# Gates of the last two heads in the keys' tile, earlier loads for the output product, last down products after the last up ones

**Profiler page.** The page is one execution under the profiler, slowest core; times in us unless marked ns, Lnnn a source line. Parts: engine busy times, 40 slices in busy tenths (PEclk is TensorE's granted clock), DMA queues, the critical chain, the costliest instruction groups (busy, mean ns, idle before and its releaser), DMA issues.

```text
span 3018.3 us, 37922 instructions
## 1 busy us (share of the span) xinstructions
PE 2734.8 (91%) x15764; PEld 2135.5 (71%) x15764; DVE 1714.4 (57%) x2639; ACT 1172.5 (39%) x1837; POOL 80.1 (3%) x142
## 2 busy tenths in 40 slices
PE   5999998978888879888999999996989999999994
PEld 3787776855676754467888888874457888888883
DVE  3214236776788762645565565652355766767775
ACT  5213224564666650434465555641131222222122
POOL 0000001000000000000000000000000000000000
PEclk8999999989999998989999999997999999999998
DMA  5232222046010104200001110103011111111111
GB/s 227 83 111 99 84 73 103 29 140 209 22 36 15 64 10 160 82 21 29 29 29 36 43 36 29 36 29 139 1 49 42 42 56 49 56 49 42 42 35 56
DMA packets 52154, 190.33 MB, mean 63 GB/s; under 512 B 5776, under 2 KB 6160, under 8 KB 51984
## 3 DMA queue, kind: packets, MB, share of 16 engines
q1 hardware_dynamic: 44640, 161.18, 15.3%
q0 software_dynamic: 7344, 26.74, 2.2%
HBM read 156.96 MB, written 30.93 MB: 62 GB/s over the span
## 4 chain that ended last, share of the span: by engine, by line
PE 78%; DVE 12%; ACT 4%; issue 2%; DMA 1%; POOL 0%; POOLq 0%; SPq 0%; DVEq 0%; ACTq 0%
PE bank L430 76%; DVE z L1428 1%; PE bank L1060 1%; PE bank L1210 1%; DVE states_hi L2471 1%; DMA w<-w_ada 1%; PE bank L2193 1%; DVE z L1434 1%; DVE rows L2471 1%; DVE w_r L2370 0%; DVE z L1419 0%; ACT z L1612 0%; DVE tb L1371 0%; DVE h_high L1749 0%; ACT z L1610 0%
## 5 line engine op out<-in xcount | busy, mean ns | idle before, releaser
L430 PE MATMUL bank<-X_r,wp 128*128 128x512 f32 x1408 | 434.0, 389 | 0.0
L430 PEld LDWEIGHTS bank<-X_r,wp 128*128 128x128 f32 x1408 | 264.7, 188 | 55.3
L430 PE MATMUL bank<-hT_low,wp 128*128 128x512 f32 x704 | 274.8, 390 | 1.4 <-DVE hT_low L2813 1.4
L430 PE MATMUL bank<-h_low_r,wh 128*128 128x512 f32 x640 | 254.5, 398 | 8.7 <-DVE w_r L2370 5.8
L430 PE MATMUL bank<-wd,fa 128*128 128x512 f32 x1056 | 249.9, 397 | 10.1 <-issue 9.0
L430 PE MATMUL bank<-h_high_r,w_r 128*128 128x512 f32 x640 | 250.9, 392 | 0.0
L430 PE MATMUL bank<-h_high_r,wh 128*128 128x512 f32 x640 | 250.6, 392 | 0.0
L430 PEld LDWEIGHTS bank<-wd,fa 128*128 128x128 f32 x1056 | 198.9, 189 | 59.4 <-issue 9.4
L1747 DVE TENSOR_TENSOR prod<-bank,rows 128x512 f32<-128x512 f32 x208 | 142.3, 684 | 135.6 <-PE bank L430 135.6
L430 PE MATMUL bank<-h_low,w 128*128 128x512 f32 x528 | 210.7, 399 | 4.4 <-DVE w_r L1259 4.4
L430 PE MATMUL bank<-h_high,w_r 128*128 128x512 f32 x528 | 208.4, 395 | 0.0
(11 more groups left out here) (432 smaller groups left out, 5116.4 us busy)
## 6 DMA issues: line engine op xcount, KB each, us to landing
w<-w_ada SPq DMA_DIRECT2D x60, 512.0 KB, 5.3
w<-w_up SPq DMA_DIRECT2D x44, 512.0 KB, 3.8
w<-w_hg SPq DMA_DIRECT2D x40, 512.0 KB, 3.2
w<-w_in SPq DMA_DIRECT2D x33, 512.0 KB, 3.3
ahead_kept<-ahead POOLq DMA_DIRECT2D x29, 512.0 KB, 3.4
w<-w_down SPq DMA_DIRECT2D x22, 512.0 KB, 3.2
raw<-ahead_kept SPq DMA_DIRECT2D x9, 512.0 KB, 4.0
mixT<-mix_kept SPq DMA_DIRECT2D x8, 512.0 KB, 8.0
```

The lines of the kernel that those rows point to most:

```text
L430: return t.e.matmul(o, lhsT, rhs, start=start, stop=stop, skip_group_check=True)
```

**Old kernel.**

- runs: 3014.02, 3020.3, 4252.1 us; median 3020.3
- profiled execution: 3020.46 us; span 3018.3 us; mean granted TensorE clock 0.959
- TensorE busy: 2734.8 us (91%)
- VectorE busy: 1714.4 us (57%)
- ScalarE busy: 1172.5 us (39%)
- chain that ended last: 78% TensorE, 12% VectorE, 4% ScalarE

**Task.**

```python
# HGRN2 mixer, 8 heads of 128, over 256 context tokens and then 1024 latent tokens, in both directions
q, zf_fwd, zf_bwd, v, g = jnp.split(h @ w_in, 5, axis=-1)
q = heads(jax.nn.silu(q))
f = lb[d] + (1.0 - lb[d]) * jax.nn.sigmoid(zf)      # logf = log f, k = 1 - f
...
scores = jnp.where(mask, jnp.einsum('bhnik,bhnjk->bhnij', qe, ke), 0.0)   # chunks of 64
o_intra = jnp.einsum('bhnij,bhnjv->bhniv', scores, v)
o_inter = jnp.einsum('bhnik,bhnkv->bhniv', q * jnp.exp(b), s_start)
...
o = rmsnorm_2(o_fwd + o_bwd, g_gain)                # per head
y = (o * jax.nn.silu(g)) @ w_out
lat = lat + g1 * y
# feed-forward, 2816 channels, with a centred depthwise convolution over three positions
u = dwconv(modulate(rmsnorm_2(lat, norm_g), sh2, sc2) @ w_up, conv_w, conv_b)
gate, val = jnp.split(u, 2, axis=-1)
lat = lat + g2 * ((jax.nn.silu(gate) * val) @ w_down)
out = rmsnorm_2(lat, final_g)
```

**Change tried.** It has three parts.

1. For heads 6 and 7 `gate_steps` now begins with the gates: they need only the head's backward scores `("score", h, 1)`, and go into the tile k, which nothing reads after the scores (`gate_in`); the squares and the norm follow, in qe as before. The offsets of the two gate streams change from 0 and -300 to 30 and -100.
2. `hgo_sync` takes the kept heads 3 to 5 first, then three weight tiles; the other four weight tiles when head 6's outputs are in their banks; the kept heads 0 to 2 when head 6 is gated; the fourth ring tile; and only the residual rows wait for `phase_done`. The gate row is formed after `k == 6`.
3. In the feed-forward the gate row is multiplied into the down weights (`dscale`, VectorE, before ScalarE rounds them), and `residual_vector` gives way to one addition per bank. The tenth group of down products moves behind the last up products, with the last two `dscale` ahead of it and the last two `dsplit` after its third row tile; the last block's activation and the last two down weights get tiles in `hT_low`, which is free after the last up product. The final scaling of a row tile comes after the additions of the next.

```diff
         def gate_steps(part):
             for h in range(part, 8, 2):
+                if h >= 6:
+                    yield ("need", ("score", h, 1))
+                    yield ("ws", "g", h)
+                    for t in range(NB):
+                        yield from hg_halves("g", h, t)
                 yield ("need", ("o", h, 1))
                 yield ("osq", h)
                 yield ("osum", h)
                 yield ("onorm", h)
-                yield ("ws", "g", h)
-                for t in range(NB):
-                    yield from hg_halves("g", h, t)
+                if h < 6:
+                    yield ("ws", "g", h)
+                    for t in range(NB):
+                        yield from hg_halves("g", h, t)
                 yield ("gate", h)
...
-            (channel_steps(), 380), (recurrence_steps(0), 80), (recurrence_steps(1), 0), (gate_steps(0), 0),
-            (gate_steps(1), -300), (projection_steps(0), 220), (projection_steps(1), 50))
+            (channel_steps(), 380), (recurrence_steps(0), 80), (recurrence_steps(1), 0), (gate_steps(0), 30),
+            (gate_steps(1), -100), (projection_steps(0), 220), (projection_steps(1), 50))
...
                 elif kind == "g":
-                    a.wait_ge(o_norm, on_vector["onorm", h] + 1)
+                    if h >= 6:
+                        a.wait_ge(*q_full("score", h, 1, 1))
+                    else:
+                        a.wait_ge(o_norm, on_vector["onorm", h] + 1)
...
         def hgo_sync(s):
-            send(s, ("hgo", RING - 1))
             s.wait_ge(*Q.full(first3["cf", 6, 1]))
             s.wait_ge(*Q.full(first3["cf", 7, 1]))
             for h in range(3, 6):
                 s.wait_ge(kept_from[h % 2], 32 + 16 * (h // 2 + 1))
                 s.e.dma_start(mix[h], mix_dram[h]).then_inc(ld_mix, 16)
-            s.wait_ge(phase_done, 8)
+            send(s, ("hgo", RING - 2))
+
+            for g in range(NB):
+                s.wait_ge(*Q.full(first3["o", 6, 1, g]))
             for i, h in enumerate(HEADS[RING:]):
                 s.e.dma_start(hw[i], w_hgo[h]).then_inc(ld_ow[i], 16)
+            s.wait_ge(hg_out[0], 4)
+            for i, h in enumerate(HEADS[RING:]):
                 if h < 3:
                     s.wait_ge(kept_from[h % 2], 32 + 16 * (h // 2 + 1))
                     s.e.dma_start(mix[h], mix_dram[h]).then_inc(ld_ow[i], 16)
+            send(s, ("hgo", RING - 1))
+            s.wait_ge(phase_done, 8)
...
-                if k == 3:
+                if k == KT - 2:
                     row_tensor(t, order4[early:early + NB], first4, 16)
...
-            if j and j % FGROUP == 0:
+            late = j >= FT - FGROUP
+            if j and j % FGROUP == 0 and not late:
                 order5 += [("down", j // FGROUP - 1, t) for t in range(TT)]
-            order5.append(("dsplit", j))
-        order5 += [("down", NG - 1, t) for t in range(TT)]
+            order5 += [("dscale", j), ("dsplit", j)] if not late else []
+        order5 += [("dscale", j) for j in range(FT - FGROUP, FT)] + [("down", NG - 2, t) for t in range(3)]
+        order5 += [("dsplit", j) for j in range(FT - FGROUP, FT)]
+        order5 += [("down", NG - 2, t) for t in range(3, TT)] + [("down", NG - 1, t) for t in range(TT)]
...
+        act_of = [acts[j % 3] for j in range(FT - 1)] + [hT_low[:, 0:2, :]]
+        wd_of = [wd[j % FGROUP] for j in range(FT - FGROUP)] + [hT_low[:, 2 + 2 * i:4 + 2 * i, :] for i in range(FGROUP)]
...
+                elif kind == "dscale":
+                    j = step[1]
+                    w = W.ap(("down", j))
+                    v.wait_ge(*W.landed(("down", j)))
+                    v.e.tensor_tensor(w, w, gate_row, ALU.mult).then_inc(d_scaled, 1)
...
                 elif kind == "down":
                     _, q, t = step
-                    residual_vector(v, X2, t, (n, n + 1))
-                    if q == NG - 1:
-                        v.wait_ge(x_rs, len(norms2) + TT + t + 1)
-                        v.e.scalar_tensor_tensor(out=X2[:, t, :], in0=X2[:, t, :], scalar=ss[:, t:t + 1], in1=gain_row,
+                    for g in range(NB):
+                        at = X2[:, t, bank_cols(g)]
+                        v.wait_ge(*Q.full(n + g))
+                        v.e.tensor_tensor(at, at, Q.ap(n + g), ALU.add).then_inc(Q.empty(n + g), 1)
+                    for last in ([t - 1] if q == NG - 1 and t else []) + ([t] if (q, t) == (NG - 1, TT - 1) else []):
+                        v.wait_ge(x_rs, len(norms2) + TT + last + 1)
+                        v.e.scalar_tensor_tensor(out=X2[:, last, :], in0=X2[:, last, :], scalar=ss[:, last:last + 1], in1=gain_row,
                                                  op0=ALU.mult, op1=ALU.mult).then_inc(f_out2, 1)
...
                 elif kind == "dsplit":
                     j = step[1]
-                    if j >= FGROUP:
+                    if j >= FT - FGROUP:
+                        a.wait_ge(*Q.full(first5["up", NU - 1, 1]))
+                    elif j >= FGROUP:
                         a.wait_ge(*down_full(j // FGROUP - 1))
-                    a.wait_ge(*W.landed(("down", j)))
-                    a.e.activation(wd[j % FGROUP][:, 0, :], W.ap(("down", j)), ACT.Copy).then_inc(d_high, 1)
+                    a.wait_ge(d_scaled, j + 1)
+                    a.e.activation(wd_of[j][:, 0, :], W.ap(("down", j)), ACT.Copy).then_inc(d_high, 1)
```

More of the change, by code:

```diff
@@ L2005, in recurrence_steps, with gate_in @@
                     yield ("done", ("o", h, d))
+        def gate_in(h):
+            return "k" if h >= 6 else "qe"
         def gate_steps(part):
             for h in range(part, 8, 2):
+                if h >= 6:
[3 more added lines that the diff above has]
+                        yield from hg_halves("g", h, t)
                 yield ("need", ("o", h, 1))
@@ L2073, in model3 @@
                 "onorm": lambda: (reads("qe") + has("o"), [("DVE", 1.3)]),
-                "g": lambda: (has("qe"), [("PE", 2.75), ("ACT", 0.7, "gate"), ("DVE", 0.7)]),
-                "gate": lambda: (reads("qe") + has("o"), [("DVE", 1.3)]),
+                "g": lambda: (has(gate_in(step[1])), [("PE", 2.75), ("ACT", 0.7, "gate"), ("DVE", 0.7)]),
+                "gate": lambda: (reads(gate_in(step[1])) + has("o"), [("DVE", 1.3)]),
             }[kind]()
@@ L2487, in hgrn_vector @@
                 elif kind == "g":
-                    at = tile["qe"][:, bank_cols(step[2])]
+                    at = tile[gate_in(h)][:, bank_cols(step[2])]
                     v.wait_ge(g_sig, on_scalar[step] + 1)
@@ L2494, in hgrn_vector @@
                         v.wait_ge(*q_out("g", h, g))
-                    v.e.tensor_tensor(otile[part], otile[part], tile["qe"], ALU.mult).then_inc(hg_out[part], 1)
+                    v.e.tensor_tensor(otile[part], otile[part], tile[gate_in(h)], ALU.mult).then_inc(hg_out[part], 1)
             v.e.drain().then_inc(phase_done, 1)
@@ L2639, in hgrn_scalar @@
                 elif kind == "g":
-                    a.wait_ge(o_norm, on_vector["onorm", h] + 1)
+                    if h >= 6:
+                        a.wait_ge(*q_full("score", h, 1, 1))
+                    else:
+                        a.wait_ge(o_norm, on_vector["onorm", h] + 1)
                     a.wait_ge(*Q.full(n))
                     gate_tables(a)
-                    a.e.activation(tile["qe"][:, bank_cols(step[2])], Q.ap(n), ACT.Sigmoid).then_inc(g_sig, 1)
+                    a.e.activation(tile[gate_in(h)][:, bank_cols(step[2])], Q.ap(n), ACT.Sigmoid).then_inc(g_sig, 1)
             a.e.drain().then_inc(phase_done, 1)
@@ L2872, in ffn_vector @@
                     v.wait_ge(d_high, j + 1)
-                    b = wd[j % FGROUP]
+                    b = wd_of[j]
                     v.e.tensor_tensor(b[:, 1, :], W.ap(("down", j)), b[:, 0, :].bitcast(F32), ALU.subtract).then_inc(d_low, 1)
@@ L2907, in ffn_vector @@
                     v.wait_ge(a_high, j + 1)
[L2908 removed]
+                    v.e.tensor_tensor(act_of[j][:, 1, :], fgate, act_of[j][:, 0, :].bitcast(F32), ALU.subtract).then_inc(a_low, 1)
                 elif kind == "row" and step == rows5[0]:
@@ L2956, in ffn_scalar @@
                     j = step[1]
-                    if j >= 3:
+                    if j == FT - 1:
+                        a.wait_ge(*Q.full(first5["up", NU - 1, 1]))
+                    elif j >= 3:
                         a.wait_ge(*down_full((j - 3) // FGROUP))
                     a.wait_ge(gated, j + 1)
-                    a.e.activation(acts[j % 3][:, 0, :], fgate, ACT.Copy).then_inc(a_high, 1)
+                    a.e.activation(act_of[j][:, 0, :], fgate, ACT.Copy).then_inc(a_high, 1)
                 elif kind == "down" and step[1] == NG - 1:
                     t = step[2]
-                    a.wait_ge(x_sum, 2 * TT * (2 + NG - 1) + 2 * t + 2)
+                    for g in range(NB):
+                        a.wait_ge(*Q.out(n + g))
                     a.settle()
```

7 lines of the change are left out of this document (3 added, 4 removed).

**Effect.** Change in run time: -1.6%.

| | before | after |
|---|---|---|
| median of the runs | 3022.34 us (four, 3014.02 to 4252.1) | 2973.98 us (four, 2973.23 to 2976.78) |
| profiled execution, span | 3020.46, 3018.3 us | 2974.57, 2972.6 us |
| granted TensorE clock, mean | 0.959 | 0.964 |

The ratio is 0.9843, with a 95% interval of 0.9828 to 0.9858: 1.6% less, where 1.2% (2986 us) was forecast. One run of the kernel before took 4252.1 us, about 40% more than its other runs, and is left out of the ratio.

The account below looks back on a forecast made before the run. TensorE, busy 91% of the span, was taken as the bound, with time to win only at two seams. 18.4 + 1.4 + 33.1 - 18.0 = 34.9 off 3020.46 us gave 2986 us; 8-in-10 range 2965 to 3004.

Parts of the forecast that it names:

- Seam one: End of the chunked recurrence: earlier gates and loads start the second output product sooner; gain 18.4 us, bounds 5.6 to 22.8.
- No idle start: Start of the second output product: no idle time before it, so its first 24 matmuls run faster; gain 1.4 us.
- Head 6's gates: Moved forward into gaps before head 7's first outputs: 5.4 us lost or about 3 won; taken as 0.
- The offsets: Gate streams' new starting offsets may reorder earlier heads; TensorE hardly waits there, so 5 us allowed either way.
- The middle: Feed-forward: scaling the down weights makes TensorE pause 1.8 us in each of ten odd blocks; 18.0 lost, bounds 0 and 24.
- Seam two: Kernel's end: last down products after the last up ones, final scalings later; gain 33.1 us, bounds 11 and 35.
- seam one giving nothing: Rival: head 6's gates or the new stream order delay head 7's chain by the tail's saving; 3005 us, chance 0.12.
- the absence of pauses: Rival: no pauses in the feed-forward's odd blocks, the slack being larger than the rows suggest; 2968 us, chance 0.08.
- 5.72 us between tiles: Rival: the last row tiles still come 5.72 us apart, ScalarE setting the pace; 3008 us, chance 0.04.
- The falling clock: Rival: each odd-block pause drops the matmul clock for the next up tile; slower, 3087 us, chance 0.02.
- the one pause that the prediction set against the rule: A single TensorE pause of 2.08 us within dense work, which left the granted clock at 1.00.

Follow-up runs that it names:

- e5: Changed kernel up to the end of the second output product, with the feed-forward of the kernel before; 2996.63 us, ratio 0.9907.
- e1: Kernel before with one number changed: the even gate stream's starting offset 30 instead of 0; 3010.33 us, ratio 0.9965.
- e3: Kernel before with only the feed-forward's part of the change, mixer and second output product as before; 3009.20 us, ratio 0.9954.
- e6: Changed kernel with the old order of SyncE's loads ahead of the second output product; 2989.50 us, ratio 0.9879.
- e2: Changed kernel with the two old starting offsets of the gate streams, 0 and -300; 2989.36 us, ratio 0.9887.
- e4: Changed kernel with the down weights' scaling ahead of the activation on VectorE, in blocks 1 to 19; 2967.12 us, ratio 0.9817.
- e8: e4 with the next block's second up weights also split ahead of the scaling and the activation; 2961.57 us, ratio 0.9788.
- e7: Changed kernel with each row tile's final scaling directly behind its own additions; 2991.24 us, ratio 0.9885.

**Why the prediction was right.**

Point by point, by its own steps:

- **Seam one, 18.4.** 18.8 in the trace, the product 0.27 us behind the last matmul of the mixer and the fourth weight no one's wait (e5). The sum of 29.4 us from the scores to the end came out at 28.96, and its terms hold one by one: 4.8, 12.3, 2.6 and 1.9 us for the first outputs, the gates, the second outputs and the sum of squares, where 5.2, 12.8, 2.6 and 2.0 were said. The product started at 2063.66 and not near 2076 because the scores came 11.8 us earlier. That the difference is 18.8 is in part luck: the stretch of before was taken as it stood in that one profile, with head 7's outputs at the lower clock; e1 and e3 show it at 42.5 and 48.3, so the gain is 13.6 to 19.4. The bounds given, 5.6 to 22.8, hold it.
- **No idle start, 1.4.** The first 24 matmuls of the product did take 1.5 us less (10.54 against 12.02). Behind the wait of 8.19 us the first 3 us ran at a granted 0.50; without it they ran at 1.00, as in e5, while e6, with a wait of 6.47, has 12.06. But P to F is only 0.2 shorter in the profile of after; 163.8 to 166.6 in all the kernels with the early loads. Their waits are the same where this was read, 13.1 us in after and in e5; the same matmuls took 153.5 us at a granted 0.96 in after and 150.7 at 0.98 in e5. Why the clock differs there is open.
- **Head 6's gates, 0 between -5.4 and +3.** Under the old offsets they cost 2.3 to 3.3 (e2), within the bound; under the new ones the heads of after and of e1 differ by -1.5 to +1.5 (721.32 to 724.24 for the same mixer, against 722.78), and the idle times by 0.2 to 0.4. This last comparison has the odd stream's offset in it, which e1 left alone.
- **The offsets, "5 either way".** This is the term that was mis-sized, put at 0 in the sum: 6.2 alone (e1), 11.0 with the moved gates (e2), of which 8.2 and 9.2 are idle time. TensorE does wait in the heads, 47 of 729 us, in many pieces of up to 8.9 us; I had read that it hardly waits there. The heads' 7.7 and A's 4.1, neither of them in the sum, make 11.8 us; the other terms together came out 1.1 short. This is the distance from 2986 to 2974, but for 1 us.
- **The middle, 18.0.** 18.85: ten odd blocks at 1.9. The 1.8 of the prediction runs from start to start and came out at 1.75 (a wait of 1.59 and 0.16 for the end of the matmul ahead); the 0.14 lost behind the wait was not in the sum. The chain (scaling, rounding, remainder, next remainder) is as predicted, and moving the scaling shrinks the pauses (e4) and, with the split moved too, removes them (e8).
- **Seam two, 33.1.** 33.65. The last scaling ends 25.8 us after the last group's first matmul (2969.31 - 2943.51), where "some 26" was said. e7 shows that the late scaling makes 13.7 of it. How the rest divides between the order of the last products and the multiplies saved was not tried.

The rivals: seam one giving nothing is refuted by e5, the absence of pauses by the waits, 5.72 us between tiles by the timeline. The falling clock is refuted by ten pauses in 700 us of dense matmuls at a granted 1.00. The Trainium skill (TensorE: Matmul & The Clock Gate, "A second HAM failure mode: psum-queue depth-cycling") has a kernel whose short idles between groups come frequently enough to swing the clock. With idles of 1.6 us, 68 us apart, the trace here shows no swing. The page does not say how frequent is enough, so this need not contradict it, and the one pause that the prediction set against the rule could not. What shorter distances would do, no run here shows.

The three large terms of the sum, seam one, the middle and seam two, were right for the right reasons, with the clock's share of seam one as luck. The order of the heads, as large as the miss, was allowed for in the range and not worked out. Not tried: the early loads without the moved gates, so the 6 us of e6 hold for the loads behind moved gates alone.

**What to carry to other kernels.**

Before comparing whole times, cut both traces at events that come once and ahead of the change: here 4 to 8 us of scatter in an untouched stage hid half of e4's gain. When an operation moves from a place with cover to one in a tight chain, find what stands behind it on its engine that another engine needs soonest, and put that ahead: the same scaling cost 1.9 us an odd block behind the activation, 0.56 ahead of it, and nothing with the split of the next up weights moved ahead of both. In an order made by a planner, a starting offset is a change of its own and deserves its own row in the sum.

**What the runs showed of the hardware.**

- A wait of 1.6 us costs TensorE 1.9: the matmul ahead of it ends without a next one over it (0.16), and the first one behind it lasts 0.50 instead of 0.39. It is seen ten times, and again with waits of 0.26 (e4), which cost 0.56.
- The same tail of the mixer, with nearly the same waits, took 47.8 and 48.3 us in two kernels with one mixer (before, e3: granted clock 0.71 and 0.68) and 42.5 in e1 (0.78), where another offset had reordered the work ahead: a stretch broken by waits of 1.5 to 8 us can lie 5 us apart by its clock alone. Eight profiles with the moved gates and the early loads had it within 0.3 us.
- The stage ahead of A, which no kernel here changes, ends 8 us apart in twelve profiles. Why was not tried.
- TensorE's idle time in the heads repeats within 0.2 us over six profiles, while the same 4932 matmuls take 681.8 to 684.6 us.
